# One transposed input shared by mixers, routing and finishing, refilled tile by tile behind each layer norm

## The diff under test

`xT` is allocated once, outside the loop over layers, and takes the place of `x1T`. The eight `xt` steps at the start of the mixers and of the routing are gone. A new stage ahead of the loop, `build_first_input`, transposes the x of the input. In the mixers, a step `xt` (tile, half) now transposes four 128x128 blocks of one token tile after its first layer norm, and ScalarE copies them all. The steps of tile 0 stand between the output projections of tiles 2 and 3, and those of tiles 1 to 3 behind the last projection and norm. In the finishing stage the eight `xt` steps stand at the very end of the plan.

```diff
@@ mixer_plan
-    steps = [("xt", k) for k in range(8)]
-    steps += [("lr",), ("qd", 0), ...
+    steps = [("lr",), ("qd", 0), ...
@@
-    steps += [s for i in range(4) for s in (("wo", i, 0), ("wo", i, 1), ("ln1", i))]
+    turn = [[("xt", i, half) for half in range(2)] for i in range(4)]
+    for i in range(4):
+        steps += [("wo", i, 0), ("wo", i, 1), ("ln1", i)]
+        if i >= 2:
+            steps += turn[i - 2]
+    steps += turn[2] + turn[3]
@@ build_mixers
-    xT = sb("xT", [P, 8, 512])
+    xT = keep["xT"]
@@ ScalarE
-            if kind == "xt" and step in A.number:
-                copy_out(step, xT[:, a[0], :])
+            if kind == "xt":
+                i, half = a
+                copy_out(step, xT[:, 4 * half:4 * half + 4, toks(i)])
@@ TensorE
             if kind == "xt":
...
+                i, half = a
+                if A.reused(step):
+                    eng.wait_ge(act_bank_copied, A.last_user(step))
+                b = A.bank(step)
+                eng.wait_ge(ln_done, i + 1)
+                for k in range(4):
+                    ins = flip(b[:, toks(k)], x[:, i, :].rearrange("p (m k) -> p k m", k=8)[:, 4 * half + k, :])
+                ins.then_inc(act_bank_full, 1)
             elif kind == "lr":
-                eng.wait_ge(act_bank_copied, A.nth(("xt", 7)))
-                eng.wait_ge(dve_bank_copied, V.nth(("xt", 6)))
@@ routing_plan
-    steps = [("xt", k) for k in range(8)] + [("rt", i) for i in range(4)] + [("scale",)]
+    steps = [("rt", i) for i in range(4)] + [("scale",)]
@@ build_experts
-    x1T, w_gu, w_dn = keep["x1T"], keep["w_gu"], keep["w_dn"]
+    x1T, w_gu, w_dn = keep["xT"], keep["w_gu"], keep["w_dn"]
@@ finish_plan
-            + [("rows", 2), ("ln2", 1)] + ple[3] + [("ln2", 2), ("row_sums", 3), ("ln2", 3)])
+            + [("rows", 2), ("ln2", 1)] + ple[3] + [("ln2", 2), ("row_sums", 3), ("ln2", 3)] + [("xt", i, half) for i in range(4) for half in range(2)])
@@ new
+def build_first_input(nc, ctx, keep, sem):
+
+    banks = [ctx.enter_context(nc.psum_tensor(f"first_bank{n}", [P, 512], F32)) for n in range(8)]
+    full, copied = sem("first_bank_full"), sem("first_bank_copied")
+    block = ctx.enter_context(nc.Block())
+
+    @block.tensor
+    def _(eng):
+        for k in range(8):
+            for i in range(4):
+                ins = eng.transpose(banks[k][:, P * i:P * i + P], keep["x"][:, i, :].rearrange("p (m k) -> p k m", k=8)[:, k, :], keep["ident"][:, :])
+            ins.then_inc(full, 1)
+
+    @block.vector
+    def _(eng):
+        for k in range(8):
+            eng.wait_ge(full, k + 1)
+            eng.tensor_copy(keep["xT"][:, k, :], banks[k][:, :]).then_inc(copied, 1)
+        eng.wait_ge(copied, 8)
@@ prog
+        keep["xT"] = sb("xT", [P, 8, 512])
         phase(nc, build_constants, T, keep)
+        phase(nc, build_first_input, keep)
         with nc.Fori(0, depth) as layer:
             phase(nc, build_mixers, T, layer, W, keep)
             with ExitStack() as shared:
-                keep["x1T"] = shared.enter_context(nc.sbuf_tensor("x1T", [P, 8, 512], F32))
```

More of the change, by code:

```diff
@@ L162, in mixer_plan @@
 def mixer_plan():
-    steps = [("xt", k) for k in range(8)]
-    steps += [("lr",), ("qd", 0), ("qd", 1), ("kvd",), ("rq",), ("kr",), ("rk",), ("krs",), ("q", 0)]
+    steps = [("lr",), ("qd", 0), ("qd", 1), ("kvd",), ("rq",), ("kr",), ("rk",), ("krs",), ("q", 0)]
     steps += [("mqn", h) for h in range(4)] + [("mkn", h) for h in range(4)]
@@ L234, in mixer_banks @@
         kind = s[0]
-        if kind == "xt":
-            (by_act if s[1] % 2 else by_dve).append(s)
-        elif kind in ("lr", "qd", "kvd", "kr", "rq", "rk", "mqn", "mkn", "mv", "q", "k", "v", "u", "cg", "cq", "ck",
+        if kind in ("xt", "lr", "qd", "kvd", "kr", "rq", "rk", "mqn", "mkn", "mv", "q", "k", "v", "u", "cg", "cq", "ck",
                       "cv", "ms", "mo", "krt", "go", "gc", "gv", "so", "glu", "wo", "mp", "sp", "mqr", "gate", "yt"):
@@ L887, in _ @@
                 eng.wait_ge(*dve.latest)
[L888 to L892, removed]
+            if kind == "krs":
                 eng.wait_ge(rope_in, 32)
@@ L1826, in build_experts @@
     plan = routing_plan()
-    keys_act = [s for s in plan if s[0] in ("rt", "sh") or (s[0] == "xt" and s[1] % 2)]
-    keys_dve = [s for s in plan if s[0] in ("cnt", "tot", "sg", "sd", "lt", "lo") or (s[0] == "xt" and not s[1] % 2)]
+    keys_act = [s for s in plan if s[0] in ("rt", "sh")]
+    keys_dve = [s for s in plan if s[0] in ("cnt", "tot", "sg", "sd", "lt", "lo")]
     def sb(name, shape, dt=F32):
@@ L1969, in _ @@
             kind, a = step[0], step[1:]
[L1970 to L1973, removed]
+            if kind == "rt":
                 act.wait_ge(act_bank_full, A.nth(step))
@@ L1978, in _ @@
                 act.wait_ge(x1_stored, 16)
-                act.wait_ge(act_bank_full, A.nth(("xt", 7)))
-                act.wait_ge(dve_bank_full, V.nth(("xt", 6)))
                 act.mul(x[:, :, :], x[:, :, :], alpha).then_inc(scaled, 1)
@@ L2314, in finish_plan @@
     return (ple[0][0:1] + [("pt", 0), ("pt", 1)] + ple[0][1:] + [("rows", 0)] + ple[1] + [("rows", 1), ("ln2", 0)] + ple[2]
-            + [("rows", 2), ("ln2", 1)] + ple[3] + [("ln2", 2), ("row_sums", 3), ("ln2", 3)])
+            + [("rows", 2), ("ln2", 1)] + ple[3] + [("ln2", 2), ("row_sums", 3), ("ln2", 3)] + [("xt", i, half) for i in range(4) for half in range(2)])
 def build_finish(nc, ctx, T, layer, W, keep, sem):
-    x, x1T, ident, eps = keep["x"], keep["x1T"], keep["ident"], keep["eps"]
+    x, x1T, ident, eps = keep["x"], keep["xT"], keep["ident"], keep["eps"]
     plan = finish_plan()
-    keys_act = [s for s in plan if s[0] in ("pt", "pg")]
+    keys_act = [s for s in plan if s[0] in ("pt", "pg", "xt")]
     keys_dve = [s for s in plan if s[0] == "pp"]
@@ L2393, in _ @@
             kind, a = step[0], step[1:]
-            if kind == "pt":
+            if kind == "xt":
+                i, half = a
+                eng.wait_ge(act_bank_full, A.nth(step))
+                act(eng.copy(x1T[:, 4 * half:4 * half + 4, toks(i)], A.bank(step)[:, :].rearrange("p (k t) -> p k t", k=4)).then_inc(act_bank_copied, 1), act_bank_copied)
+            elif kind == "pt":
                 eng.wait_ge(act_bank_full, A.nth(step))
@@ L2466, in _ @@
             kind, a = step[0], step[1:]
-            if kind == "pt":
+            if kind == "xt":
+                i, half = a
+                if A.reused(step):
+                    eng.wait_ge(act_bank_copied, A.last_user(step))
+                b = A.bank(step)
+                eng.wait_ge(tile_done, i + 1)
+                for k in range(4):
+                    ins = flip(b[:, toks(k)], x[:, i, :].rearrange("p (m k) -> p k m", k=8)[:, 4 * half + k, :])
+                ins.then_inc(act_bank_full, 1)
+            elif kind == "pt":
                 eng.wait_ge(p_in, 16)
@@ L2524, in build_constants @@
     block = ctx.enter_context(nc.Block())
-    names = [n for n in keep if n in T and n != "x"]
+    names = [n for n in keep if n in T and n not in ("x", "xT")]
     @block.sync
```

## What the kernel has to compute

```python
for i in range(2):
    parts = split(x @ w_in[i])                        # uses x transposed
    mix = sum(gate[n] * (branch[n](parts) @ w_branch[i, n]) for n in range(4)) @ w_out[i]
    x = layer_norm(alpha * x + mix, ln1_g[i], ln1_b[i])
    ffn = moe(x, router_w[i], experts[i]) + shared(x)  # router and shared expert use x transposed
    ple = sigmoid(x @ ple_gate_w[i]) * (p[i] @ ple_w[i])   # uses x transposed
    x = layer_norm(alpha * x + ffn + ple, ln2_g[i], ln2_b[i])
return x
```

## Baseline

| what | value |
|---|---|
| median of 3 runs (lowest, highest) | 3088.09 us (3087.98, 3091.88) |
| the profiled execution | 3083.72 us, span 3082.2 us |
| TensorE matmul busy | 2941.1 us (95%) |
| TensorE weight load, overlapping | 1356.1 us (44%) |
| VectorE, ScalarE, GpSimd busy | 887.8, 568.7, 415.0 us |
| DMA mean | 215 GB/s |
| granted TensorE clock, 740 to 775 us | 1.00 |
| granted TensorE clock, 785 to 790 us | 0.69 |
| granted TensorE clock, 1549 to 1556 us | 0.74 |

### Profiler output for the unedited kernel

One profiled execution on the slowest core, in us unless ns is written; L12 is line 12 of the kernel. 1 busy time (PEld: TensorE's weight loads), 2 busy tenths in 40 slices (PEclk: granted clock), 3 DMA queues, 4 the chain that ended last, 5 costly groups with the idle time before them and its releaser, 6 DMA issues. The chain is left out here.

```text
span 3082.2 us, 38285 instructions
## 1 busy us (share of the span) xinstructions
PE 2941.1 (95%) x15256; PEld 1356.1 (44%) x15256; DVE 887.8 (29%) x1606; ACT 568.7 (18%) x1200; POOL 415.0 (13%) x572
## 2 busy tenths in 40 slices
PE   8999999899799999998989999998998999999988
PEld 3546544447433333333345465454474333333333
DVE  1112375213521111111711123762135211111117
ACT  2231232110111111111121312321101111111111
POOL 1000067000010000002210000670000100000022
PEclk9999999999999999999999999999999999999999
DMA  7121152330779999997461211523307799999974
GB/s 157 55 68 56 41 106 62 55 115 22 310 299 417 417 418 416 418 419 274 183 129 55 68 55 49 98 62 55 122 15 316 305 418 417 417 417 418 418 273 176
DMA packets 225350, 662.14 MB, mean 215 GB/s; under 512 B 46432, under 2 KB 126976, under 8 KB 175744
## 3 DMA queue, kind: packets, MB, share of 16 engines
q1 hardware_dynamic: 199104, 583.84, 50.5%
q0 software_dynamic: 26048, 75.63, 7.7%
HBM read 614.37 MB, written 61.80 MB: 219 GB/s over the span
## 5 line engine op out<-in xcount | busy, mean ns | idle before, releaser
L1139 PE MATMUL act_bank<-xT,wring 128*128 128x512 f32 (+1 forms) x1728 | 768.1, 598 | 3.9 <-DMA wring<-in_w_in_dram 1.8
L2182 PE MATMUL expert_gu_bank<-expert_w_gu,expert_rows_T 128*32 128x512 f32 (+1 forms) x5120 | 679.5, 594 | 0.0
L1139 PEld LDWEIGHTS act_bank<-xT,wring 128*128 128x128 f32 (+1 forms) x1728 | 321.3, 189 | 409.9 <-issue 407.1
L2182 PEld LDWEIGHTS expert_gu_bank<-expert_w_gu,expert_rows_T 128*32 128x32 f32 (+1 forms) x5120 | 197.6, 115 | 408.5 <-issue 397.1
L2213 PE MATMUL expert_y_bank<-expert_w_dn,expert_hidden 128*32 128x512 f32 (+1 forms) x2560 | 349.9, 596 | 0.9 <-ACT expert_hidden L1996 0.9
L1953 POOL DMA_INDIRECT expert_xg<-x_scratch,expert_token_col x96 | 97.4, 1015 | 1109.9 <-PE expert_x_bank L2156 979.2
L2017 DVE TENSOR_TENSOR expert_hidden<-expert_hidden,expert_gu_bank 128x256 f32<-128x256 f32 x96 | 40.4, 421 | 676.8 <-ACT expert_hidden L1966 676.8
L2213 PEld LDWEIGHTS expert_y_bank<-expert_w_dn,expert_hidden 128*32 128x32 f32 (+1 forms) x2560 | 93.9, 115 | 183.8 <-issue 171.4
L982 DVE SCALAR_TENSOR_TENSOR thm<-thm,dve_bank 128x512 f32<-128x512 f32 x64 | 44.1, 688 | 395.6 <-PE dve_bank L1139 395.1
L1966 ACT ACTIVATE expert_hidden<-expert_gu_bank 128x256 f32<-128x256 f32 x96 | 36.8, 383 | 643.2 <-PE expert_gu_bank L2182 643.2
L2143 DVE COPY expert_rows_out<-expert_y_bank 128x512 f32<-128x512 f32 x96 | 66.4, 692 | 269.2 <-PE expert_y_bank L2213 269.0
(11 more groups left out here) (371 smaller groups left out, 2805.6 us busy)
## 6 DMA issues: line engine op xcount, KB each, us to landing
expert_w_gu<-in_exp_w_gate_dram SPq DMA_DIRECT2D x128, 1024.0 KB, 15.4
expert_w_gu<-in_exp_w_up_dram SPq DMA_DIRECT2D x128, 1024.0 KB, 19.5
expert_w_dn<-in_exp_w_down_dram SPq DMA_DIRECT2D x128, 1024.0 KB, 14.8
wring<-in_w_in_dram SPq DMA_DIRECT2D x50, 1024.0 KB, 5.4
y_scratch<-expert_rows_out SPq DMA_DIRECT2D x96, 512.0 KB, 15.1
wring<-in_w_branch_dram SPq DMA_DIRECT2D x12, 1024.0 KB, 5.0
wring<-in_w_out_dram SPq DMA_DIRECT2D x8, 1024.0 KB, 5.1
expert_w_gu<-in_ple_gate_w_dram SPq DMA_DIRECT2D x4, 2048.0 KB, 21.5
```

Of the source, the lines that this page charges most:

```text
L1139: ins = mm(out, lhs, rhs, start=n == 0, stop=n == len(pairs) - 1)
L2182: ins = mm(bg[b][c:c + n, :].rearrange("p (a n) -> p a n", a=2), xgT[:, b, k, c:c + n], w_gu[:, e % R, :, k, :], start=k == 0, stop=k == 7)
```

## Timing with the edit

The kernel now needs 0.86% more time.

| | before | after |
|---|---|---|
| median (lowest, highest), 6 runs each | 3089.99 us (3087.59, 3102.33) | 3120.25 us (3114.51, 3133.97) |
| ratio, 95% interval | 1 | 1.0086 (1.0067 to 1.0106) |
| the profiled execution, its span | 3083.72 us, 3082.2 us | 3122.41 us, 3120.2 us |
| mean granted TensorE clock | 0.981 | 0.973 |

The ratio puts the loss at 0.0086 x 3090 = 26.6 us (20.7 to 32.8); the two medians lie 30.3 us apart, inside that interval. The forecast was 3107 us with a range to 3113, and the sum in it 20.2 us. The two profiled executions lie 38 us apart; the last experiment shows what is known of why that is more than the ratio.

The account below looks back on a forecast made before the run. TensorE was taken to set the pace, by when it gets its first real matmul in each stage. 9.2 + 3.4 + 6.6 + 1.0 = 20.2 us of loss, a little less if cold matmuls are fewer: 3107 us, range 3099 to 3113.

Parts of the forecast that it names:

- Extra first stage: Program start: transposes as their own stage, then a stage change and later weight requests, delay the first projection by 9.2 us.
- Layer 2's mixers get nothing back from the transposes that left: Second layer's mixers: the first projection already waited for its weights, so removing the transposes there gives nothing.
- Half clock at the first projection: Mixers' start, each layer: without transposes to raise the clock, about 3.5 us at half speed, +1.7 us each, +3.4 together.
- Transposes in and behind the output projection: Mixers to routing, each layer: 0.9 us inside the output projection, 2.4 us after the last norm; +3.3 each, +6.6 together.
- Routing: Routing's start: loses 5.8 us of transposes, but later waits follow the stage's start, so nothing comes back.
- Finishing: End of finishing: the last transposes hide behind the output store except for some 0.5 us, twice: +1.0 us.

Follow-up runs that it names:

- the last experiment: Both kernels, the one before and the changed one, profiled a second time with nothing changed: before 3092.36 us, after 3120.84 us.

## Review

### Why the prediction was wrong in size

The main cause of the loss is that TensorE gets its first real matmuls later and runs them at half clock. The transposes had kept it busy while the first weights of a stage arrived, and that time was nearly free. In their new places they delay what follows: 7.7 us at the first projection of the program, 3.6 us per layer around the first norm, 1.2 us in finishing. In their old places they had also run while the clock rose: without them it costs 4.4 us at the first projections and 5.1 us net in routing. The forecast missed the last of these. The whole change costs 26.6 us (ratio 1.0086); with only routing's transposes moved behind the first norm the kernel lost 16.7 us, with only the mixers' transposes moved, into the extra first stage and the end of finishing, 10.5 us.

- **Extra first stage, forecast +9.2 us: the mechanism was right.** Mixer weights are requested only when the mixers begin, at 20.14 us, and arrive 6 us later. TensorE's first projection starts at 26.20 instead of 18.54 us, +7.7. The forecast had taken 6.7 us for the transfer and 2.65 us for the stage change; here they took 6.1 and 1.4 us. In the second pair of profiles the delay was 8.2 us.
- **Layer 2's mixers get nothing back from the transposes that left: right.** The first projection waited 1.79 us for its weights before the change, behind the transposes; after it, it starts on their arrival behind 15.25 us without work. With transposes nobody reads put in front of it, the projection of layer 1 still started at 26.25 us.
- **Half clock at the first projection, forecast 1.7 us in each layer: mechanism right, size about right.** Its 16 matmuls took 9.97 us instead of 7.07 in layer 1 and 8.52 instead of 7.06 in layer 2: 2.9 + 1.5 = 4.4 us instead of 3.4. In the four profiles without transposes at the start of the mixers it was 1.3 to 2.9 us each time and 3.4 to 4.4 us for both layers, so the single size was partly luck.
- **Transposes in and behind the output projection, forecast 0.9 + 2.4 us per layer: right.** Eight transposes delay the last projection by 0.9 us, and the way from the last norm to the next stage grew from 2.61 to 5.27 us, 2.7 us.
- **Routing, forecast to gain and lose nothing: this step failed.** It said that what follows the transposes keeps its distance from the stage's start, because the loads and the store of x end TensorE's waits. That half was right: the scaling of x started 18.86 us into the stage before and after. But it took for granted that TensorE would reach these waits in time, and so put the clock in routing at nothing. Routing's matmuls began 2.0 us sooner in the stage, but ran at a granted clock of 0.5 to the end, 3.62 us for 16 instead of 1.95: 13.7 us for all 64 instead of 7.3. The shared expert's first 16 matmuls, behind them, took 8.3 us instead of 7.1. These 7.5 us used up the head start, the whole wait for weights (1.15 us) and 2.4 of the 3.05 us of the wait for VectorE, and left 2.0 us of loss in layer 1; in layer 2 the loss was 3.1 us. The second pair of profiles has 3.7 and 3.1 us. With 32 unread transposes at the start of routing, the matmuls took 1.95 us again at a clock of 1.00 and the stage got 2.7 and 3.1 us shorter. The forecast had counted 3.5 us of slow clock at each first projection and none in routing, where it lasted through all 13.7 us of the matmuls.
- **Finishing, forecast 0.5 us twice: right in sum.** From the last norm to the next stage, 9.8 us instead of 8.9; from the last norm to the program's end, 5.5 instead of 5.2. These are single readings: two other kernels with the same transposes in finishing needed 8.2 and 9.1 us to the next stage, so the first 0.9 us is no firmer than the spread.

The terms as measured: 7.7 + 4.4 + 2 x (0.9 + 2.7) + 5.1 + 1.2 = 25.6 us, against 26.6 from the ratio. The forecast's sum of 20.2 lacked the 5.1 us of routing (6.8 in the second pair of profiles). Its time of 3107 us had also been set 1 us under that sum, on a median of 3 runs, 3088.09, that lies 3 us under the 3090.97 of 23. That the other terms agree so well is partly luck, as each is read from one pair of profiles.

The Trainium skill, in TensorE: Matmul & The Clock Gate, Part 1 (The HAM clock gate), says of the clock that "the default state is throttled, and activity releases the throttle". The trace agrees on the first half: the first projection of the changed kernel began at a granted clock of 0.50, behind 9.1 us without work. By the second half alone one would expect routing's matmuls to release it; in this trace they ran for 13.7 us without a pause by the profile, and it stayed at 0.5.

The two profiles compared first differ by 38 us, some 12 us more than the terms above add up to. About 6 us of that is no effect of the change: TensorE waits for VectorE some 3 us in each layer's sliding-window attention, and a second profile of the kernel before does so too (6.7 us of waits there, 1.3 in the first). The other 7 us are a wait of 4.5 us for the second block of mixer weights, with 2.4 us of slow clock behind it. Whether the change has a part in that stays open. It was missing in a second profile of the changed kernel, but over eight profiles it occurred in 2 of 8 starts of the mixers without transposes and in none of 8 with them. Its cause was not found.

### What to carry to other kernels

Work that a stage does while its first weights are on the way was nearly free here; moving it to the stage before put it on that stage's path and left an idle engine in its old place. Before taking early TensorE work away, ask what runs next and at what clock: here the clock rose under 32 transposes and stayed up for the 64 matmuls behind them, and these matmuls alone ran at half clock to their end. A preparation done once before a loop is better put in a stage that is waiting for loads anyway: as a stage of its own it delayed the first real matmul by 7.7 us. No run here tried that placement.

### What the runs showed that was not expected

- Adding 64 transposes that nobody reads (32 per layer) made the changed kernel's routing stages 2.7 and 3.1 us shorter, measured to the transposes of the first shared hidden tile.
- The granted clock stayed at 0.5 through 13 us in which the profile shows TensorE busy all the time with routing's matmuls. They took 3.62 us for 16 in every routing stage looked at without transposes ahead of it: layer 1 and 2 of the changed kernel, again in its second profile, and in both layers with the half behind the norm alone. It was at 1.00 for the same matmuls where transposes had run first. Why these matmuls keep the clock but do not raise it, no run here shows.
- VectorE can fall behind GpSimd in the attention and stay behind. In before's second profile the softmax scaling took 1.77 us beside a GpSimd product, and TensorE waited 1.15 us for it:

```profile
423.44 0.69 DVE L1078 TENSOR_TENSOR work<-work,small 128x512 f32<-128x512 f32 x1
...
463.08 1.40 POOL L597 TENSOR_TENSOR work<-work 128x576 f32<-128x576 f32 x1
463.26 1.77 DVE L1078 TENSOR_TENSOR work<-work,small 128x512 f32<-128x512 f32 x1
...
465.18 1.50 PE L1150 MATMUL act_bank<-ident,work 128*128 128x128 f32 x12 [1.15 <-DVE work L1078]
```

  The first of these lines is the same scaling of the same size, at a moment without GpSimd work: 0.69 us. The Trainium skill, GPSIMD Engine Reference, section Specifications, lists the SBUF interfaces as shared with VectorE, with contention when a VectorE instruction has two SBUF inputs; this line has a scale read beside its tile, and the overlap fits that: 1.34 to 1.78 us beside GpSimd's large products in that profile, 0.69 us without. No run here took the GpSimd work away, and the first profile of before has products of 1.24 to 1.65 us there with only 1.3 us of waits, so what makes the stretch slow in one execution and not in another is not shown.
